# Layer 2's projection of per-layer inputs, computed between the input and the output product of the recurrence

## The chip, the cores and the metric

The kernel runs on one core of one Trainium2 chip. The metric is the device time of one execution in microseconds (us). Before the change it is 1843.87 us, the median of 3 runs (1843.35 to 1846.43).

## The reference, cut to what matters

One inference step of a 4-layer trunk for 256 prompt tokens and 8 sample tokens (T = 264 columns in the kernel), model width 1024. Layer 0 and 3 mix tokens by a state-space scan, layer 1 by block-sparse attention, layer 2 by a gated linear recurrence (RG-LRU). Each layer ends in the same way:

```python
hn = rmsnorm(h, W['norm_mlp'][i])
h = h + jnp.square(jax.nn.relu(hn @ W['mlp_w_up'][i])) @ W['mlp_w_down'][i]
gate = jax.nn.sigmoid(rmsnorm(h, W['norm_ple'][i]) @ W['ple_w_gate'][i])
h = h + (p[i] @ W['ple_w_proj'][i]) * gate
```

`p[i]` is an input with 256 features per token. So `p[i] @ W_proj` needs nothing that the layer computes. In layer 2 the mixer is

```python
gate_br, x_br = jnp.split(xn @ w_in, 2, axis=-1)
# x_br: causal conv, then two block-diagonal gate products with sigmoid -> a, u
h = a_t * h + u_t                      # scan over the tokens
y = gelu(gate_br) * hs ; out = y @ w_out
```

## The kernel before, in words

Activations lie channel-major: 8 tiles of 128 channels by 264 tokens. A product with a weight matrix runs in chunks of 1024 x 256 weights. SP loads a chunk into one of four buffers (`raw`), ScalarE copies it to the high half (`whi`, fp32r), VectorE subtracts to get the low half (`wlo`), and TensorE does 48 products for it (2 column tiles x 8 input tiles x 3 products: L565 to L567, high x high, low x high, high x low) into PSUM pair `G[0]` or `G[1]`. The split of a chunk is done two chunks ahead, in the engines' loops over the chunks (`split`): ScalarE's waits until TensorE has done the chunk whose buffer it takes (`s_mm`), VectorE's waits for ScalarE's (`s_hi`), TensorE waits for VectorE's (`s_lo`). The order on every engine is written out by hand; waits are on semaphores.

Layer 2 has the stages lru_in (8 chunks), lru_out (4), up (16), down (16) and gate (4).

In lru_in (`lru`), TensorE does after the first chunk the transposes of the recurrence's states (`states`, bank 2, which is the first half of PSUM pair `A[1]`), copied out by ScalarE (L1452, L1453, `s_lTe`). After chunks 2 to 5 it does the block-diagonal products of `gates` into `A[0]` and `A[1]` (L978, L979). ScalarE does tanh (L1414), exp, sqrt (L1438) and, at the end, gelu of the gate branch (L1426, four pairs of tiles) and the high halves of the mixer's output (`out_high`, L1443). VectorE evicts, convolves, scans (L2516), multiplies with the gelu (`gated`, L2523) and makes the low halves (`out_low`, L2527), which start the first chunk of lru_out. Between that chunk and the second, TensorE transposes the last rows of the recurrence (`rows`).

In `mlp_ple`, GpSimd loads p (`prow`, `prow8`) and the projection's weights (`wp`) at the start of up (L1849 to L1851). Between up and down, TensorE transposes p with six transposes into `A[0]` (shown by the line of the helper `tr`, L524), and VectorE copies it to `pT` (L2597). In the gate, TensorE projects in four groups `proj(u)` of four fp32 products each (L1050, two instruction records each), into `A[0]` and `A[1]` in turn: group 0 before the first chunk, 1 after the second, 2 after the third and 3 before the last. For each pair of tiles VectorE evicts the gate (`t1`, L2616), ScalarE takes tanh (L1530), VectorE multiplies with the projection from PSUM (L2621), adds to `h` (L2624), applies the next norm's gains (L1982), does the split of a chunk and the next layer's low half (L1992).

Of the kernel before, what the change touches and what calls it, by code (L numbers as in the profile page):

```python
# [27 lines left out]
P = 128  # L28
D = 1024
KT = D // P  # L30
# [51 lines left out]
def build_trunk(nc, t_in, t_out):  # L82
# [3 lines left out]
    with ctx:  # L86
# [3 lines left out]
        def sem(name):  # L90
            return ctx.enter_context(nc.semaphore(name))
# [146 lines left out]
        mpl2, _ = row(x1 + 5120, [("pT", [P, 2, T]), ("t1", [P, 2, T])])  # L238
        mpl.update(mpl2)
        ml.update(mrl)  # L240
        ml.update(mpl)
        aH, aL = ml["aH"], ml["aL"]

# [42 lines left out]
        s_sout = [sem(f"s_sout{b}") for b in range(2)]  # L286
        s_gsq, s_gq = sem("s_gsq"), sem("s_gq")
        s_dt7 = sem("s_dt7")
        s_dtr, s_dtd, s_gr, s_gb = sem("s_dtr"), sem("s_dtd"), sem("s_gr"), sem("s_gb")
        s_yz, s_gv, s_gs, s_yn, s_yh, s_mixh, s_mixl = (  # L290
            sem("s_yz"), sem("s_gv"), sem("s_gs"), sem("s_yn"), sem("s_yh"), sem("s_mixh"), sem("s_mixl"))
# [228 lines left out]
        def _(pe):  # L520
# [443 lines left out]
            def lru():  # L964
                def states():
                    pe.wait_ge(s_lld, 16 * 4)
                    for k in range(KT):
                        tr(bank[2][:, k * 24:(k + 1) * 24], L["lcst"][:, k * P:(k + 1) * P], 24)
                    for k in range(KT):
                        t_ = tr(bank[2][:, 192 + k * 8:200 + k * 8], L["lst"][:, k * P:(k + 1) * P], 8)  # L970
                    t_.then_inc(s_lT, 1)
                def gates(n):

                    pe.wait_ge(s_lc, n + 1)
                    pe.wait_ge(s_lpool, n // 2 + 1)
                    if n >= 2:
                        pe.wait_ge(s_lth, n - 1)
                    mm(A[n % 2][:, 0, 0:T], L["wax"][:, n, :], L["xc"][:, n, :], start=True, stop=True)  # L978
                    mm(A[n % 2][:, 1, 0:T], L["wax"][:, 8 + n, :], L["xc"][:, n, :], start=True, stop=True).then_inc(s_lg, 1)  # L979

                def after_in(it, u):
                    r = it * 4 + u
                    if r == 0:
                        states()
                    if 2 <= r < 6:
                        gates(2 * r - 4)
                        gates(2 * r - 3)
                project(stage[2, "lru_in"], xH, xL, norm=6, after=after_in, peel=True)

                def rows(it, u):  # L990

                    if u:
                        return
                    pe.wait_ge(s_lth, KT)
                    for k in range(KT):
                        tr(A[0][0:LAST, k // 4, (k % 4) * P:(k % 4 + 1) * P], L["XR"][:, k, 256:256 + LAST], P)
                    for k in range(KT):
                        t_ = tr(A[1][0:9, k // 4, (k % 4) * P:(k % 4 + 1) * P], L["hs"][:, k, 255:T], P)
                    t_.then_inc(s_loT, 1)
                project(stage[2, "lru_out"], lo_["oH"], lo2["oL"], after=rows, pairs=mix_count(1))  # L1000

            def mlp_ple(i):
                late_q = 16 * (i // 3)

                def spread_up(it, u):
                    k = SPREAD_UP.get(4 * it + u)
                    if k is None:
                        return
                    if k == 2:
                        pe.wait_ge(s_std, 3 * i + 2)  # L1010
                    pe.wait_ge(s_add, late_q + 2 * (k - 1))
# [6 lines left out]
                pe.wait_ge(s_ple, 48 * (i + 1))  # L1018
                pe.wait_ge(s_std, 3 * i + 2)
                for k in range(2):  # L1020
                    for c in range(2):
                        tr(A[0][:, k, c * P:(c + 1) * P], ml["prow"][:, c, k * P:(k + 1) * P], P)
                    t_ = tr(A[0][:, k, SEQ:T], ml["prow8"][:, k * P:(k + 1) * P], NB)
                t_.then_inc(s_pT, 1)

                def acts(u):
                    if u < 4:
                        pe.wait_ge(s_aL, 16 * i + 4 * (u + 1))
                def spread_down(it, u):
                    k = SPREAD_DOWN.get(8 * it + u)  # L1030
                    if k is None:
                        return
                    if k == 6:
                        pe.wait_ge(s_pTe, i + 1)
                    else:
                        pe.wait_ge(s_add, late_q + 12)
                    spread_b(k)
                project(stage[i, "down"], aH, aL, ready=acts, after=spread_down if i in SSD_LAYERS else None, peel=i in SSD_LAYERS)
                pe.wait_ge(s_pTe, i + 1)
                if i in SSD_LAYERS:  # L1040
                    pe.wait_ge(s_add, late_q + 16)

                def proj(u):
                    if u == 1:
                        pe.wait_ge(s_std, 3 * i + 3)
                    if u >= 2:
                        pe.wait_ge(s_pje, 4 * i + u - 1)
                    for m in range(2):
                        for k in range(2):
                            t_ = mm(A[(u + 1) % 2][:, m, 0:T], ml["wp"][:, k, (2 * u + m) * P:(2 * u + m + 1) * P],  # L1050
                                    ml["pT"][:, k, :], start=(k == 0), stop=(k == 1))
                    t_.then_inc(s_pj, 1)

                def before(u):
                    if u in (0, 3):
                        proj(u)

                def after(it, u):
                    if u in (1, 2):
                        proj(u)  # L1060
                project(stage[i, "gate"], pin["pH"], pin["pL"], norm=3 * i + 2, ready=before, after=after)

# [39 lines left out]
        def _(act):  # L1102
# [305 lines left out]
            def lru():  # L1408
# [36 lines left out]
                for u in range(4):  # L1445
                    split(st, 0, u)
                    if u == 0:
                        root(6)
                    first_tap(u)
                    if u == 0:  # L1450
                        act.wait_ge(s_lT, 1)
                        fn(L["lstT"][:], bank[2][:, 0:192].rearrange("p (k s) -> p k s", s=24), ACT.Copy)  # L1452
                        fn(L["lh0"][:], bank[2][:, 192:256].rearrange("p (k b) -> p k b", b=8), ACT.Copy).then_inc(s_lTe, 1)  # L1453
# [13 lines left out]
                one_decay(1)  # L1467
                root_of(0)
                root_of(1)
                for u in range(3):  # L1470
                    gelu(u)
                out_high(0)
                gelu(3)
                out_high(1)
                out_high(2)
                split(st, 1, 3)
# [9 lines left out]
            def mlp_ple(i):  # L1486
# [38 lines left out]
                for u in range(4):  # L1525
# [4 lines left out]
                    fn(ml["t1"][:], ml["t1"][:], ACT.Tanh, scale=0.5).then_inc(s_tg, 1)  # L1530
# [26 lines left out]
        def _(pool):  # L1557
# [259 lines left out]
            def lru():  # L1817
                c0 = stage[2, "lru_in"]["c0"]
                XR, xc, lpr, lspre = L["XR"], L["xc"], L["lpr"], L["lspre"]

                def by_channel(lo, n):
                    return colB[:, lo:lo + n].unsqueeze(2).to_broadcast([P, n, NB])
                pool.wait_ge(s_lTe, 1)
# [22 lines left out]
            def mlp_ple(i):  # L1846
                pool.wait_ge(s_stored, i + 1)
                pool.wait_ge(s_ev, stage[i, "up"]["c0"])
                pool.dma_start(ml["wp"][:], t_in["ple_w_proj"][i].rearrange("(k p) n -> p k n", p=P)).then_inc(s_ple, 16)  # L1849
                pool.dma_start(ml["prow"][:], t_in["p_prompt"][i][0].rearrange("(c t) d -> t c d", c=2)).then_inc(s_ple, 16)  # L1850
                pool.dma_start(ml["prow8"][:], t_in["p_sample"][i].rearrange("b s d -> (b s) d")).then_inc(s_ple, 16)  # L1851
                c0 = stage[i, "up"]["c0"]

                def act_square(r, b):
# [63 lines left out]
        def _(dve):  # L1918
# [662 lines left out]
            def mlp_ple(i):  # L2581
# [14 lines left out]
                dve.wait_ge(s_pT, i + 1)  # L2596
                V.tensor_copy(ml["pT"][:], A[0][:, :, 0:T]).then_inc(s_pTe, 1)  # L2597

                def down(r, p):
                    V.tensor_tensor(ml["t1"][:], G[p][:, :, 0:T], bc(rstd[:], 2), ALU.mult).then_inc(s_ev, 1)  # L2600
                    dve.drain()
                    hr = h[:, ds(r * 2, 2), :]
                    V.tensor_tensor(hr, hr, ml["t1"][:], ALU.add)
# [6 lines left out]
                t1 = ml["t1"]  # L2610
                for r in range(4):
                    if r == 0:
                        split(st, 0, r)
# [4 lines left out]
                        low(3 * i + 3, r - 1)  # L2618
                    dve.wait_ge(s_tg, 4 * i + r + 1)
                    dve.wait_ge(s_pj, 4 * i + r + 1)  # L2620
                    V.scalar_tensor_tensor(t1[:], t1[:], 1.0, A[(r + 1) % 2][:, :, 0:T], ALU.add, ALU.mult).then_inc(s_pje, 1)  # L2621
                    dve.drain()
                    hr = h[:, 2 * r:2 * r + 2, :]
                    V.scalar_tensor_tensor(hr, t1[:], 0.5, hr, ALU.mult, ALU.add)  # L2624
# [53 lines left out]
```

## Time and profile before

| what | value |
|---|---|
| median of 3 runs | 1843.87 us |
| profiled execution: own time, span | 1844.22 us, 1842.6 us |
| mean granted TensorE clock | 0.962 |
| busy: TensorE, VectorE, ScalarE, GpSimd | 93%, 70%, 53%, 30% of the span |
| lru_in | TensorE 1007.4 to 1064.3 us |
| lru_out starts | 1074.5 us |
| gate of layer 2 | TensorE 1293.6 to 1325.3 us |

Times in the views are microseconds from the span's start. The chain of waits is followed back from the last instruction: at each step to what released it, or to the instruction before it on its engine. A line with square brackets tells how long the engine sat idle before the instruction, and what ended it. PEclk 1.00 is the granted clock of 2.4 GHz, 0.50 that of 1.2 GHz. Matmul records overlap, since they are pipelined; the step from one start to the next tells what one costs.

### The profile page before, as it was taken

Reading aid. Unit: us, or ns where it says so; the run is one execution under the profiler, and the core shown is the slowest. Engines: PE = TensorE matmul, PEld = TensorE weight load, DVE = VectorE, ACT = ScalarE, POOL = GpSimd, SP = SyncE. Lnnn points to the kernel's source line nnn. Section 1 sums busy time; section 2 is a strip of 40 time slices with the busy share of each in tenths; the row PEclk is TensorE's granted clock in tenths of the full one; section 3 lists DMA queues with packets and bytes.
Section 4 is the critical chain, followed back from the end, with each engine's and each line's share of the span. In section 5 each row is a group of like instructions: output and inputs, shape, how many; then the busy total and the mean of one; then the engine's idle time right before and its main releaser. Section 6 shows DMA issues by size and latency. Waiting matters only on the chain.

```text
span 1842.6 us, 35255 instructions
## 1 busy us (share of the span) xinstructions
PE 1710.4 (93%) x13391; PEld 1604.9 (87%) x13391; DVE 1298.7 (70%) x2622; ACT 979.0 (53%) x1768; POOL 556.2 (30%) x547
## 2 busy tenths in 40 slices
PE   7998989999999467899999979999999988999998
PEld 6998779999998323699999979999999977999997
DVE  6987977666677786455556885554789799776565
ACT  4465646764445675255334655533455655667443
POOL 2502324541221434144112124411241133355211
PEclk9999999999999676999999989999999999999999
DMA  7766368886688999665555436555458755688750
GB/s 224 211 201 222 123 196 253 247 275 210 200 295 284 346 329 411 239 203 181 170 182 163 159 106 212 181 175 174 136 160 251 229 164 164 206 256 276 237 199 25
DMA packets 292434, 390.51 MB, mean 212 GB/s; under 512 B 9162, under 2 KB 259218, under 8 KB 292198
## 3 DMA queue, kind: packets, MB, share of 16 engines
q1 hardware_dynamic: 254884, 254.90, 43.6%
q0 software_dynamic: 37232, 133.63, 21.0%
q8 instruction: 88, 1.44, 0.3%
q14 instruction: 54, 0.44, 0.1%
q10 hardware_dynamic: 176, 0.09, 0.0%
HBM read 365.96 MB, written 23.22 MB: 211 GB/s over the span
## 4 chain that ended last, share of the span: by engine, by line
PE 69%; DVE 15%; ACT 5%; issue 4%; DMA 2%; DVEq 2%; POOL 2%; POOLq 1%; ACTq 0%; SPq 0%
PE G L565 21%; PE G L566 20%; PE G L567 20%; DVE wlo L1927 4%; ACT whi L1114 2%; PE A L1050 2%; PE A L524 1%; PE A L899 1%; DMA pg<-in_cache_k 1%; DVE xbc L2111 1%; DVE pg L2328 1%; DVE stz L2000 1%; DVE stx L2173 1%; DVE stz L2173 1%; DVE pg L2326 1%
## 5 line engine op out<-in xcount | busy, mean ns | idle before, releaser
L1927 DVE TENSOR_TENSOR wlo<-raw,whi 128x2048 fp32r<-128x2048 f32 x234 | 545.9, 2333 | 278.0 <-ACT whi L1114 277.7
L1114 ACT ACTIVATE whi<-raw 128x2048 fp32r<-128x2048 f32 x234 | 447.8, 1914 | 502.8 <-PE G L567 498.6
L565 PE MATMUL G<-xH,whi 128*128 128x264 f32 x2112 | 605.4, 287 | 8.4 <-DVE wlo L1927 4.4
L566 PE MATMUL G<-xH,wlo 128*128 128x264 f32 x2112 | 599.2, 284 | 0.0
L567 PE MATMUL G<-xL,whi 128*128 128x264 f32 x2112 | 599.0, 284 | 0.0
L565 PEld LDWEIGHTS G<-xH,whi 128*128 128x128 f32 x2112 | 398.7, 189 | 20.8 <-DVE wlo L1927 7.4
L566 PEld LDWEIGHTS G<-xH,wlo 128*128 128x128 f32 x2112 | 399.1, 189 | 0.1
L567 PEld LDWEIGHTS G<-xL,whi 128*128 128x128 f32 x2112 | 396.8, 188 | 0.0
L565 PE MATMUL G<-aH,whi 128*128 128x264 f32 x1024 | 292.6, 286 | 7.4 <-DVE wlo L1927 7.4
L566 PE MATMUL G<-aH,wlo 128*128 128x264 f32 x1024 | 290.8, 284 | 0.0
L567 PE MATMUL G<-aL,whi 128*128 128x264 f32 x1024 | 290.7, 284 | 0.0
L1858 POOL TENSOR_TENSOR ac<-rl 128x528 f32<-128x528 f32 x64 | 163.6, 2556 | 170.9 <-ACT rl L1495 170.8
L565 PEld LDWEIGHTS G<-aH,whi 128*128 128x128 f32 x1024 | 193.5, 189 | 10.0 <-DVE wlo L1927 8.5
L566 PEld LDWEIGHTS G<-aH,wlo 128*128 128x128 f32 x1024 | 193.7, 189 | 0.0
L567 PEld LDWEIGHTS G<-aL,whi 128*128 128x128 f32 x1024 | 192.7, 188 | 0.0
L1579 POOL TENSOR_TENSOR sums<-h 128x528 f32<-128x528 f32 x24 | 37.4, 1560 | 235.1 <-DVE xg L1982 235.1
L1338 ACT ACTIVATE pg<-pg 128x128 f32<-128x128 f32 x256 | 75.7, 297 | 39.1 <-DVE pg L2326 38.6
L2111 DVE SCALAR_TENSOR_TENSOR xbc<-T,colC,xbc 128x256 f32<-128x256 f32 x192 | 89.5, 506 | 7.5 <-ACT xbc L1205 2.3
L2589 DVE TENSOR_TENSOR aL<-ac,aH 128x528 fp32r<-128x528 f32 (+1 forms) x64 | 45.3, 708 | 61.7 <-POOL ac L1858 61.0
L565 PE MATMUL G<-yH,whi 128*128 128x264 f32 x256 | 74.1, 289 | 4.9 <-DVE yL L2285 4.7
L565 PE MATMUL G<-pH,whi 128*128 128x264 f32 x256 | 75.8, 296 | 0.0
L566 PE MATMUL G<-pH,wlo 128*128 128x264 f32 x256 | 72.7, 284 | 0.0
(487 smaller groups left out, 2920.6 us busy)
## 6 DMA issues: line engine op xcount, KB each, us to landing
raw<-in_mlp_w_up SPq DMA_DIRECT2D x64, 1024.0 KB, 5.8
raw<-in_mlp_w_down SPq DMA_DIRECT2D x64, 1024.0 KB, 5.2
raw<-in_ssd_w_in SPq DMA_DIRECT2D x48, 1024.0 KB, 5.5
pg<-in_cache_k POOLq DMA_DIRECT2D x64, 512.0 KB, 6.1
raw<-in_ssd_w_out SPq DMA_DIRECT2D x16, 1024.0 KB, 7.1
raw<-in_ple_w_gate SPq DMA_DIRECT2D x16, 1024.0 KB, 5.2
stz<-in_state_ssd POOLq DMA_DIRECT2D x28, 512.0 KB, 6.5
raw<-in_moba_w_qkv SPq DMA_DIRECT2D x12, 1024.0 KB, 9.7
```

Source lines behind the costliest of these rows:

```text
L565: mm(o, whi[u % 2][:, k, w], act_h[:, x, :], start=first, stop=False)
L566: mm(o, wlo[u % 2][:, k, w], act_h[:, x, :], start=False, stop=False)
L567: done = mm(o, whi[u % 2][:, k, w], act_l[:, x, :], start=False, stop=last)
L1050: t_ = mm(A[(u + 1) % 2][:, m, 0:T], ml["wp"][:, k, (2 * u + m) * P:(2 * u + m + 1) * P], ml["pT"][:, k, :], start=(k == 0), stop=(k == 1))
L1114: fn(whi[u % 2][:], raw[(u + 2) % 4][:], ACT.Copy).then_inc(s_hi, 1)
L1338: f = fn(pg[f"pg{j}"][:, hh, :], pg[f"pg{j}"][:, hh, :], ACT.Copy, accum_out=ms[f"sq{n % 2}"][:, j, hh:hh + 1])
L1579: gp.tensor_tensor(hh2, hr, hr, ALU.mult)
L1858: gp.tensor_tensor(ml[f"ac{b}"][:], ml[f"rl{b}"][:], ml[f"rl{b}"][:], ALU.mult).then_inc(s_ac, 1)
L1927: V.tensor_tensor(wlo[u % 2][:], raw[(u + 2) % 4][:], whi[u % 2][:].bitcast(F32), ALU.subtract).then_inc(s_lo, 1)
L2111: f = V.scalar_tensor_tensor(o, T_[:, t, k:k + SEQ], colC[:, q, ds(tile + k * CT, 1)], o, ALU.mult, ALU.add)
L2173: f = V.tensor_tensor_reduce(state[k][:, t, :], state[k][:, t, :], cB[k % 2][:, t // 2, :], 1.0, 0.0, ALU.mult, ALU.add, ys[:, t, k:k + 1])
L2589: V.tensor_tensor(aL[:, ds(r * 2, 2), :], ml[f"ac{b}"][:], aH[:, ds(r * 2, 2), :].bitcast(F32), ALU.subtract).then_inc(s_aL, 1)
```

## The change

In layer 2 alone, p and the projection's weights are loaded by GpSimd at the start of the recurrence, into other places in SBUF (`prow2`, `prow82`, `wpp`, the last in four blocks, one for each group). The six transposes go into PSUM pair `A[1]` after the second chunk of lru_in, behind a wait for `s_lTe` and for all four DMAs; ScalarE copies them to `pT2` after its second convolution tap, and the second of the `gates` products waits for that copy. After lru_in, TensorE does the four groups of products into `A[0]` and `A[1]` in turn, and ScalarE copies each to SBUF (`pre`), the first copy ahead of the gelus, the others among them. `rows` waits for the last copy. The seam between up and down of layer 2 holds no transposes any more and its gate no projection; VectorE reads `pre` instead of PSUM. `t1` of layer 2 moves to another place in SBUF, since `pre` lies where it was. The other layers stay as they are, but for a count in a wait of layer 3.

```diff
+        pre = at("pre", [P, KT, T], x1)
+        wpp = at("wpp", [P, 4, 2, 2 * P], x1 + 2 * TILE_B)
...
@@ TensorE, lru: gates, after_in
+                    if n == 1:
+                        pe.wait_ge(s_pTe, 3)
...
+                    if r == 1:
+                        pe.wait_ge(s_lTe, 1)
+                        pe.wait_ge(s_ple, 48 * 2 + 64)
+                        for k in range(2):
+                            for c in range(2):
+                                tr(A[1][:, k, c * P:(c + 1) * P], prow2[:, c, k * P:(k + 1) * P], P)
+                            t_ = tr(A[1][:, k, SEQ:T], prow82[:, k * P:(k + 1) * P], NB)
+                        t_.then_inc(s_pT, 1)
...
                 project(stage[2, "lru_in"], xH, xL, norm=6, after=after_in, peel=True)
+                pe.wait_ge(s_lth, KT)
+                for u in range(4):
+                    if u >= 2:
+                        pe.wait_ge(s_pre, u - 1)
+                    for m in range(2):
+                        for k in range(2):
+                            t_ = mm(A[u % 2][:, m, 0:T], wpp[:, u, k, m * P:(m + 1) * P], pT2[:, k, :], start=(k == 0), stop=(k == 1))
+                    t_.then_inc(s_pj, 1)
...
-                    pe.wait_ge(s_lth, KT)
+                    pe.wait_ge(s_pre, 4)
@@ TensorE, mlp_ple: the transposes stand under "if i != 2" now, and proj
-                    if u in (0, 3):
+                    if i != 2 and u in (0, 3):
                         proj(u)
...
-                    if u in (1, 2):
+                    if i != 2 and u in (1, 2):
                         proj(u)
@@ ScalarE, lru
+                    if u == 1:
+                        act.wait_ge(s_pT, 3)
+                        fn(pT2[:], A[1][:, :, 0:T], ACT.Copy).then_inc(s_pTe, 1)
...
+                def kept_pair(u):
+                    act.wait_ge(s_pj, 8 + u + 1)
+                    fn(pre[:, 2 * u:2 * u + 2, :], A[u % 2][:, :, 0:T], ACT.Copy).then_inc(s_pre, 1)
+                kept_pair(0)
                 for u in range(3):
                     gelu(u)
+                kept_pair(1)
                 out_high(0)
                 gelu(3)
+                kept_pair(2)
+                kept_pair(3)
                 out_high(1)
@@ GpSimd, lru: the loads (those of mlp_ple stand under "if i != 2" now)
+                pool.wait_ge(s_xl, 28)
+                pool.dma_start(prow2[:], t_in["p_prompt"][2][0].rearrange("(c t) d -> t c d", c=2)).then_inc(s_ple, 16)
+                pool.dma_start(prow82[:], t_in["p_sample"][2].rearrange("b s d -> (b s) d")).then_inc(s_ple, 16)
+                for k in range(2):
+                    pool.dma_start(wpp[:, :, k, :], t_in["ple_w_proj"][2][k * P:(k + 1) * P, :].rearrange("p (u n) -> p u n", u=4)).then_inc(s_ple, 16)
@@ VectorE, mlp_ple: pT's copy stands under "if i != 2" now
-                    V.scalar_tensor_tensor(t1[:], t1[:], 1.0, A[(r + 1) % 2][:, :, 0:T], ALU.add, ALU.mult).then_inc(s_pje, 1)
+                    V.scalar_tensor_tensor(t1[:], t1[:], 1.0, pre[:, 2 * r:2 * r + 2, :] if i == 2 else A[(r + 1) % 2][:, :, 0:T], ALU.add, ALU.mult).then_inc(s_pje, 1)
```

## Rows read from the trace of the kernel before

**Rows 1.** The page: the chain that ended last, shares of the span by engine.

```profile
PE 69%; DVE 15%; ACT 5%; issue 4%; DMA 2%; DVEq 2%; POOL 2%; POOLq 1%; ACTq 0%; SPq 0%
```

**Rows 2.** Busy time by stretch, recurrence; columns: engines, PEclk, DMA share, GB/s.

```profile
1016.30:1064.20 47.90, 47.90 (x370) 46.78 (x368) 39.81 (x53) 33.76 (x45) 8.04 (x14) 1.00 0.47 155
...
1064.40:1074.50 10.10, 0.01 (x1) 0.04 (x1) 9.79 (x18) 5.11 (x7) 0.00 (x0) 0.65 0.00 0
...
1074.50:1077.70 3.20, 3.20 (x14) 3.20 (x15) 3.11 (x5) 2.36 (x3) 0.00 (x0) 0.50 0.00 0
```

**Rows 3.** The chain of waits, recurrence: start, us, what.

```profile
1058.64 1.92 ACT whi L1114
...
1062.84 2.06 ACT thr L1438 x2
...
1064.92 1.28 ACT L1426
...
1066.21 1.70 ACT Gt L1426 x3
...
1067.99 1.26 DVE xc L2523
...
1074.49 0.56 PE G L565
```

**Rows 4.** Timeline of TensorE, seam of layer 2: start, us, engine, line, operation.

```profile
1196.07 1.06 PE L524 MATMUL A<-ident,prow 128*128 128x128 f32 x6
```

**Rows 5.** Timeline of TensorE, gate of layer 2.

```profile
1293.61 1.95 PE L1050 MATMUL A<-pT,wp 128*128 128x264 f32 x8
...
1315.53 3.93 PE L1050 MATMUL A<-pT,wp 128*128 128x264 f32 x16
...
1319.10 0.48 PE L565 MATMUL G<-pH,whi 128*128 128x264 f32 x1
```

**Rows 6.** Timeline of ScalarE, gate of layer 2.

```profile
1301.50 1.92 ACT L1114 ACTIVATE whi<-raw 128x2048 fp32r<-128x2048 f32 x1 [2.61 <-PE G L567]
```

**Rows 7.** Timeline of VectorE, gate of layer 2.

```profile
1298.91 2.41 DVE L1927 TENSOR_TENSOR wlo<-raw,whi 128x2048 fp32r<-128x2048 f32 x1 [0.93 <-ACT whi L1114]
...
1303.45 2.29 DVE L1927 TENSOR_TENSOR wlo<-raw,whi 128x2048 fp32r<-128x2048 f32 x1 [2.12 <-ACT whi L1114]
...
1315.07 2.29 DVE L1927 TENSOR_TENSOR wlo<-raw,whi 128x2048 fp32r<-128x2048 f32 x1
...
1325.29 0.71 DVE L2616 TENSOR_TENSOR t<-G,rstd 128x528 f32<-128x528 f32 x1 [1.87 <-PE G L567]
```

**Rows 8.** Busy time by stretch, around three short idle times of TensorE.

```profile
230.80:233.30 2.50, 0.00 (x0) 0.01 (x1) 2.42 (x8) 2.18 (x4) 1.65 (x3) 1.00 0.17 52
...
234.80:238.10 3.30, 3.30 (x13) 2.21 (x12) 2.99 (x8) 0.38 (x1) 0.00 (x0) 0.50 0.00 0
...
1251.90:1255.30 3.40, 3.40 (x18) 3.40 (x18) 1.92 (x1) 0.00 (x0) 0.00 (x0) 0.51 0.77 257
...
1446.40:1448.30 1.90, 0.00 (x0) 0.00 (x0) 1.90 (x2) 1.90 (x4) 0.00 (x0) 1.00 0.00 0
...
1448.50:1452.00 3.50, 3.50 (x30) 3.31 (x29) 2.14 (x2) 3.50 (x5) 0.55 (x1) 1.00 0.68 191
```

**Rows 9.** Timeline of GpSimd, layer 2.

```profile
1022.78 1.34 POOL L1825 TENSOR_TENSOR lpr<-lstT,colB 128x64 f32<-128x64 f32 x3 [8.98 <-ACT lh L1453]
...
1106.69 0.75 POOL L1849 DMA_DIRECT2D wp<-in_ple_w_proj  x1
```

**Rows 10.** Timeline of TensorE, end of the second 48 products of lru_in.

```profile
1022.09 0.28 PE L567 MATMUL G<-xL,whi 128*128 128x264 f32 x1
```

**Rows 11.** Timeline of ScalarE, start of lru_in.

```profile
1022.49 0.21 ACT L1453 ACTIVATE lh<-A 128x64 f32<-128x64 f32 x1
```

**Rows 12.** The tile prow (p of a layer): its DMAs, issue to landing.

```profile
DMA to landing us min/median/max: 4.8/6.5/8.9
```

**Rows 13.** Timeline of ScalarE, end of up of layer 2.

```profile
1198.08 0.59 ACT L1495 ACTIVATE rl<-G 128x528 f32<-128x528 f32 x1
```

More of the change, by code:

```diff
@@ L240, in build_trunk, with t1_of @@
         ml.update(mrl)
+        pre = at("pre", [P, KT, T], x1)
+        wpp = at("wpp", [P, 4, 2, 2 * P], x1 + 2 * TILE_B)
+        prow2, prow82 = at("prow2", [P, 2, PLE], x1 + 13440), at("prow82", [NB, PLE], x1 + 13440 + 2048)
+        pT2 = at("pT2", [P, 2, T], x1 + 13440 + 3072)
+        t1_2 = at("t1_2", [P, 2, T], x1 + 9344)
+        def t1_of(i):
+            return t1_2 if i == 2 else ml["t1"]
         ml.update(mpl)
@@ L288, in build_trunk @@
         s_dt7 = sem("s_dt7")
+        s_pre = sem("s_pre")
         s_dtr, s_dtd, s_gr, s_gb = sem("s_dtr"), sem("s_dtd"), sem("s_gr"), sem("s_gb")
@@ L1017, in mlp_ple @@
                     pe.wait_ge(s_add, late_q + 10)
[L1018 to L1024, printed above, removed]
+                if i != 2:
+                    pe.wait_ge(s_ple, 48 * (i + 1) + (16 if i == 3 else 0))
+                    pe.wait_ge(s_std, 3 * i + 2)
+                    for k in range(2):
+                        for c in range(2):
+                            tr(A[0][:, k, c * P:(c + 1) * P], ml["prow"][:, c, k * P:(k + 1) * P], P)
+                        t_ = tr(A[0][:, k, SEQ:T], ml["prow8"][:, k * P:(k + 1) * P], NB)
+                    t_.then_inc(s_pT, 1)
                 def acts(u):
@@ L1529, in mlp_ple @@
                     act.wait_ge(s_ev, g0 + u + 1)
-                    fn(ml["t1"][:], ml["t1"][:], ACT.Tanh, scale=0.5).then_inc(s_tg, 1)
+                    fn(t1_of(i)[:], t1_of(i)[:], ACT.Tanh, scale=0.5).then_inc(s_tg, 1)
                     if u:
@@ L1819, in lru @@
                 XR, xc, lpr, lspre = L["XR"], L["xc"], L["lpr"], L["lspre"]
+                pool.wait_ge(s_xl, 28)
+                pool.dma_start(prow2[:], t_in["p_prompt"][2][0].rearrange("(c t) d -> t c d", c=2)).then_inc(s_ple, 16)
+                pool.dma_start(prow82[:], t_in["p_sample"][2].rearrange("b s d -> (b s) d")).then_inc(s_ple, 16)
+                for k in range(2):
+                    pool.dma_start(wpp[:, :, k, :], t_in["ple_w_proj"][2][k * P:(k + 1) * P, :].rearrange("p (u n) -> p u n", u=4)).then_inc(s_ple, 16)
                 def by_channel(lo, n):
@@ L1848, in mlp_ple @@
                 pool.wait_ge(s_ev, stage[i, "up"]["c0"])
-                pool.dma_start(ml["wp"][:], t_in["ple_w_proj"][i].rearrange("(k p) n -> p k n", p=P)).then_inc(s_ple, 16)
-                pool.dma_start(ml["prow"][:], t_in["p_prompt"][i][0].rearrange("(c t) d -> t c d", c=2)).then_inc(s_ple, 16)
-                pool.dma_start(ml["prow8"][:], t_in["p_sample"][i].rearrange("b s d -> (b s) d")).then_inc(s_ple, 16)
+                if i != 2:
+                    pool.dma_start(ml["wp"][:], t_in["ple_w_proj"][i].rearrange("(k p) n -> p k n", p=P)).then_inc(s_ple, 16)
+                    pool.dma_start(ml["prow"][:], t_in["p_prompt"][i][0].rearrange("(c t) d -> t c d", c=2)).then_inc(s_ple, 16)
+                    pool.dma_start(ml["prow8"][:], t_in["p_sample"][i].rearrange("b s d -> (b s) d")).then_inc(s_ple, 16)
                 c0 = stage[i, "up"]["c0"]
@@ L2595, in mlp_ple @@
                     decay()
-                dve.wait_ge(s_pT, i + 1)
-                V.tensor_copy(ml["pT"][:], A[0][:, :, 0:T]).then_inc(s_pTe, 1)
+                if i != 2:
+                    dve.wait_ge(s_pT, i + 1)
+                    V.tensor_copy(ml["pT"][:], A[0][:, :, 0:T]).then_inc(s_pTe, 1)
                 def down(r, p):
-                    V.tensor_tensor(ml["t1"][:], G[p][:, :, 0:T], bc(rstd[:], 2), ALU.mult).then_inc(s_ev, 1)
+                    V.tensor_tensor(t1_of(i)[:], G[p][:, :, 0:T], bc(rstd[:], 2), ALU.mult).then_inc(s_ev, 1)
                     dve.drain()
                     hr = h[:, ds(r * 2, 2), :]
-                    V.tensor_tensor(hr, hr, ml["t1"][:], ALU.add)
+                    V.tensor_tensor(hr, hr, t1_of(i)[:], ALU.add)
                 def late_part(it, u):
@@ L2609, in mlp_ple @@
                 st = stage[i, "gate"]
-                t1 = ml["t1"]
+                t1 = t1_of(i)
                 for r in range(4):
```

## The prediction

> **What bounds the kernel now.** I read the page first. TensorE carries 69% of the chain that ended last [rows 1], so an edit pays where it shortens TensorE's queue, or what TensorE waits for, at that place. The change works in three places of layer 2, and each has its own limit.
>
> The first is the recurrence. While the input product runs (1016.3 to 1064.2) TensorE is busy 47.90 of 47.90 us at full clock; then it has no product for 10.1 us, and the output product starts with the clock at 0.50 [rows 2]. The reader should see that the idle time is ScalarE's and VectorE's time, not free: the chain through it is a split (1058.64), two square roots, a table load of 1.28, three gelus, the gated product on VectorE and the first low half, and only then TensorE (1074.49) [rows 3]. A gelu that comes later moves all behind it.
>
> The second is the seam between up and down of layer 2, where six transposes of p stand in TensorE's queue. The third is the gate. There TensorE has no gap, but VectorE hardly has one either: per pair of tiles it does an eviction, a low half, two multiply-adds, two gains and a split.
>
> **The change, part by part.** Times are those of the profiled execution.
>
> *Seam.* The six transposes go from here: 1.06 us of a TensorE that has work on both sides [rows 4]. Taken as -1.06. VectorE's copy of pT goes too; nothing waited for it.
>
> *Gate.* Four groups of fp32 products go. Two of them cost 1319.10 - 1315.53 = 3.57, one 1.78, all four 7.1 [rows 5]: that is the end at which TensorE alone binds. The other end comes from VectorE. Without the first group the first 48 products end 1.78 earlier; ScalarE's split, which waited 2.61 for them, starts at 1299.7 and ends at 1301.6 [rows 6]. VectorE is still in the split before it until 1301.32, so its own starts at 1301.7 and not 1303.45: -1.7 [rows 7]. From there VectorE runs on almost without a wait to the split that starts at 1315.07 and ends at 1317.36; this ends at 1315.66 now. It makes the low half for the last 48 products, which therefore start at about 1315.75 and not 1319.10: -3.35, and not -7.1. TensorE's queue would have been ready sooner (the second 48 can't start before the split that ends at 1301.32, so they gain 0.5, and the third 0.5 + 1.78 = 2.3), so it now stands idle from 1313.2 to 1315.75, where it used to do two groups of fp32 products. The eviction at 1325.29 waited 1.87 for TensorE; VectorE was free at 1323.42, that is 1321.7 now, and TensorE delivers at 1321.9. Both meet, and -3.35 reaches the next layer.
>
> That new idle of 2.5 us has a price of its own. After an idle of 2.50 (230.8 to 233.3) the clock stood at 0.50 soon after, for more than 3 us; after one of 1.90 (1446.4) it stayed at 1.00; at the fall of 1251.9 it was 0.51 for 3.40, which is 3.4 x 0.49 = 1.67 of lost TensorE time [rows 8]. So 0 to 1.67 comes back out of the last 48 products. The nearest row is the idle of 2.50: I take 1.65. Gate: -1.7.
>
> *Start of the input product.* Four DMAs go onto GpSimd's queue after the layer's last low half; GpSimd was idle there for 8.98 up to 1022.78, and one issue takes 0.75 [rows 9], so its own work is not late. On SP's queue nothing moves. After its second 48 products TensorE now waits for ScalarE's copy of lh, because the transposes write the bank that this copy reads. The last of these products starts at 1022.09, the next would at 1022.21; the copy ends at 1022.49 + 0.21 = 1022.70 [rows 10, 11]: 0.5 of stall. Then come the six transposes, 1.06 as at the seam. TensorE has no idle in this stage that could take this up, and the chain leaves TensorE only at 1058.64, so +1.6 reaches the recurrence. Queued behind the waiting transposes are all further products of the stage. The same wait also asks for all four DMAs: the first issue can be at 1013.8, the fourth at about 1015.8, and the landing of such transfers took 4.8 to 8.9 us [rows 12]: 1020.6 to 1024.7. Before 1022.7 it is hidden, at the latest it costs 2.0 more. The median 6.5 gives 1022.3, so I take 0. ScalarE's copy of pT2 and the wait of the second gate product behind it fall into time in which ScalarE waits for TensorE (33.76 busy of 47.90 [rows 2]): 0.
>
> *Recurrence* (times without the shift of 1.6). The first group of products is in TensorE from 1064.2 and takes 1.95 [rows 5], so it is out at 1066.15. ScalarE now waits for it, ahead of the gelus, and copies 528 columns out of PSUM, 0.59 as for rl [rows 13]: 1066.8. Queued behind this wait are the table load and the gelus, and the gated product on VectorE waits for the second of them. The load, behind the copy in the program, ends at 1068.1; two gelus of 0.57 (1.70 for three) end at 1069.25. The gated product starts at 1069.35 and not at 1067.99: +1.36. If the load stands ahead of the copy, the second gelu ends at 1068.0 and nothing is lost: 0 to 1.36. The load in the trace belongs to the gelu's line, so I take 1.36. The other three copies stand between ScalarE's waits for VectorE: 0.
>
> The row shows the load at 1.28 with the gelu 0.01 behind it. The Trainium skill (ScalarE: Activation LUTs, What ACT_TABLE_LOAD costs) adds about 1.38 of drain to each switch of set; by the page the delay would be 2.7 and the whole sum 1.4 higher. The trace does not show it, and the measurement decides.
>
> *Output product.* The fourth group waits for the second copy (behind three gelus, 1070.5) and ends at about 1072.4; the output product starts at 1074.49 + 1.36 = 1075.85. The idle of 10.1 becomes one of 3.4. If the clock stays up, 3.2 us at 0.50 are saved, at best 1.6. An idle of 2.50 was enough for a fall, so I take 0.
>
> Sum: -1.06 - 3.35 + 1.65 + 1.6 + 1.36 = +0.2. The profiled execution took 1844.22 (span 1842.6 and 1.6 around it), so 1844.4; it lies 0.35 above the median of the runs, 1843.87. In the frame of the median: 1844.1.
>
> **Rivals.** *The clock stays up.* The filled idle time and the split second one never let the clock fall: for it speaks the idle of 1.90 without a fall, against it the one of 2.50 with one. Then 1.65 of the gate comes back, 1842.4, and up to 1.6 of the output product, 1840.8. The Trainium skill (TensorE: Matmul & The Clock Gate, Part 1) says that "the default state is throttled, and activity releases the throttle"; by that rule the products put into the idle time work for this rival, and the fall after idle time in the rows agrees with it.
>
> *TensorE binds the gate, and the recurrence hides all.* All 7.1 come out, and the gelu is not late: -7.1 - 1.06 + 1.6 = -6.6, so 1837.3. For it speaks that TensorE shows no gap in the gate; against it, that VectorE's split ends at 1317.36 with hardly a wait before it.
>
> *Slower: the four DMAs land late.* Place: the wait ahead of the transposes. From 1022.7 on each microsecond is paid in full; the weights of the input product are loaded at the same time, and the slowest row gives +2.0: 1846.1. From a landing at about 1026 on it would be slower by what can be measured.
>
> *The work is not hidden.* The later products and copies push the output product: one more group of 1.78 on the path gives 1845.9. Against it: 3.4 us of room before 1075.85.
>
> **How the numbers follow.** Forecast 0.45 (1842.8 to 1845.5 for itself, clock and DMA left to their bounds in part), clock up 0.25, TensorE-bound gate 0.10, late DMAs 0.15, not hidden 0.05. About 0.2% (3.7 us) is what a measurement of this kernel can tell from no change: under 1840.2 is faster, above 1847.6 slower. Under it lies the TensorE-bound gate and a little of the clock rival: 0.12. Above lies late landing together with one more fall of the clock (2.0 + 1.67 on 1844.1 = 1847.8): 0.06. The rest, 0.82, is no change. The range 1840.5 to 1847.0 leaves these two tails out.
>
> **What would show it.** Right: TensorE idle for about 2.5 us in the gate until a low half of VectorE; a gap of some 0.5 us and six transposes after the second 48 products; the gated product 1.4 us later against the end of the input product. Wrong: a gate without a gap on TensorE, gelus that start right after the square roots, a wait on a DMA ahead of the transposes, or full clock throughout.

## The result, and the profile of the changed kernel

The changed kernel took 1851.07 us (median of 6 runs, 1847.10 to 1852.76), the kernel before 1843.7 (6 runs, 1842.09 to 1848.13): a ratio of 1.0029, 95% interval [1.0017, 1.0041]. Measured again as e0_after it took 1848.86 (11 runs) against 1845.5 (35 runs): 1.0018 [1.0008, 1.0028]. So the change makes the kernel slower: by 5.3 and 3.3 us by these ratios, by 7.4 and 3.4 us between the medians. The forecast was 1844.1 with a range of 1840.5 to 1847.0 and no change as its likeliest case; the time lies above the range. The second, larger measurement puts it only just above: 3.4 us on the 1843.87 from which the prediction starts are 1847.2.

The page of the changed kernel, the chain that ended last, answers to [rows 1]:

```profile
PE 62%; DVE 15%; issue 9%; ACT 5%; DMA 3%; POOL 2%; DVEq 2%; POOLq 1%; ACTq 0%; SPq 0%
```

TensorE still carries the chain; 7 points left PE, 5 came to issue (time in which an engine waited for nothing that the profile shows) and 1 to DMA. A share over the whole span doesn't tell where, so the rest is read stage by stage. The table gives steps between starts of TensorE's instructions, in us, each from one profiled execution.

| step of layer 2 | before | after | predicted difference | measured |
|---|---|---|---|---|
| lru_in, from the states' transposes to its last product | 48.85 | 53.80 | +1.6 | +4.95 |
| from there to the output product | 10.43 | 11.80 | +1.36 | +1.37 |
| first chunk of the output product | 7.38 | 7.44 | 0 | +0.06 |
| seam between up and down | 1.11 | 0.12 | -1.06 | -0.99 |
| down, from its first product to its last | 96.43 | 94.78 | no term | -1.65 |
| gate, from the last product of down | 31.48 | 29.65 | -1.7 | -1.83 |

Two lines are off. In down, the fall of the clock at 1251.9 [rows 8] did not come in this execution; nothing of the change lies there. The other is the first line, and it is the one that costs. The timeline of TensorE in the changed kernel shows it at the start of lru_in (columns: start, us, engine, line, operation, out<-in, count, idle before and what ended it):

```profile
1019.88 0.28 PE L576 MATMUL G<-xL,whi 128*128 128x264 f32 x1
1022.27 1.09 PE L533 MATMUL A<-ident,prow 128*128 128x128 f32 x6 [2.12 <-DMA wpp<-in_ple_w_proj]
1023.29 0.39 PE L574 MATMUL G<-xH,whi 128*128 128x264 f32 x1
```

TensorE stood for 2.12 us, and it was not ScalarE's copy of lh that ended the wait, as the sum had it, but the second half of the projection's weights. ScalarE's timeline shows that the copy was ready long before:

```profile
1020.28 0.21 ACT L1484 ACTIVATE lh<-A 128x64 f32<-128x64 f32 x1
```

It ends at 1020.49, 0.49 behind the place where the next product would have started (1020.00), which is the 0.5 of the prediction; the transposes start at 1022.27, 1.78 later. They take 1.02 to the next product, as at the seam [rows 4]. The DMA issues of 1010 to 1030 say why (columns: what, queue, count, KB each, median us from issue to landing); here is the kernel before:

```profile
raw<-in_lru_w_in SPq DMA_DIRECT2D x3, 1024.0 KB, 5.7
```

and here the changed one, for the same stretch:

```profile
raw<-in_lru_w_in SPq DMA_DIRECT2D x3, 1024.0 KB, 9.0
wpp<-in_ple_w_proj POOLq DMA_DIRECT2D x2, 512.0 KB, 6.7
prow<-in_p_prompt POOLq DMA_DIRECT2D x1, 256.0 KB, 2.9
prow<-in_p_sample POOLq DMA_DIRECT2D x1, 8.0 KB, 2.5
```

The two halves of the weights landed after 5.6 and 7.8 us, and the two chunks of lru_in beside them after 9.0 and 9.1 instead of 5.7 and 5.8. p itself, which is all that the transposes read, was there after 2.9.

The table of stretches of the changed kernel answers to [rows 8] (columns as in [rows 2]):

```profile
1017.90:1020.20 2.30, 2.25 (x19) 2.05 (x17) 1.03 (x3) 1.13 (x3) 0.00 (x0) 1.00 1.07 371
1020.20:1022.20 2.00, 0.00 (x0) 0.00 (x0) 1.90 (x4) 2.00 (x3) 1.32 (x3) 1.00 1.05 339
1024.30:1027.70 3.40, 3.40 (x17) 3.40 (x17) 3.33 (x5) 1.11 (x3) 2.83 (x4) 0.50 0.31 80
1075.20:1078.50 3.30, 0.00 (x0) 0.00 (x0) 3.17 (x7) 0.80 (x2) 0.00 (x0) 1.00 0.00 0
1078.90:1082.30 3.40, 3.40 (x18) 3.40 (x17) 2.91 (x5) 2.86 (x3) 0.00 (x0) 0.50 0.00 0
1314.80:1317.20 2.40, 0.00 (x0) 0.00 (x0) 2.40 (x3) 1.18 (x2) 0.87 (x1) 1.00 0.00 0
1317.90:1321.30 3.40, 3.40 (x18) 3.40 (x17) 3.23 (x6) 2.59 (x3) 0.54 (x1) 0.50 0.79 228
```

Two things are to be seen. From 1017.9 to 1022.2 the DMA share is full (1.05 to 1.07) at 340 to 370 GB/s, with the weights and two chunks under way together. And the idle of 2.0 (second line) is followed by 3.4 us at half the clock (third line), as the idle of 3.3 in the recurrence and that of 2.4 in the gate are. So the wait cost 1.8 beyond the 0.5, and the fall of the clock behind it 0.5 x 3.4 = 1.7 more: with the predicted 1.6 that is 5.1, near the 4.95 of the table.

The recurrence, timeline of ScalarE:

```profile
1068.89 0.61 ACT L1503 ACTIVATE pre<-A 128x528 f32<-128x528 f32 x1 [1.25 <-PE A L1014]
1069.52 1.28 ACT L1454 ACT_TABLE_LOAD   x1
1070.82 1.71 ACT L1454 ACTIVATE Gt<-Gt 128x528 f32<-128x528 f32 x3
```

and of VectorE behind it:

```profile
1072.09 1.26 DVE L2568 TENSOR_TENSOR xc<-Gt,hs 128x1056 f32<-128x1056 f32 x1 [1.44 <-ACT Gt L1454]
```

The copy of the first kept products stands ahead of the table load, and the gated product waits 1.44 for the second gelu, which is the mechanism of the prediction. The gate, timeline of TensorE:

```profile
1317.30 0.39 PE L574 MATMUL G<-pH,whi 128*128 128x264 f32 x1 [2.55 <-DVE wlo L1972]
```

The idle of 2.5 us ahead of the last 48 products is there, ended by VectorE's low half.

### The profile page after: what moved, and what is told of

It reads as the page before. It is cut to its first block, busy times and chain, and to the rows that moved or that the text cites. A ratio compares the mean times of both kernels' runs of the same rounds, so it can differ in the third digit from the quotient of the medians.

```text
span 1845.4 us, 35261 instructions
## 1 busy us (share of the span) xinstructions
PE 1709.7 (93%) x13391; PEld 1605.7 (87%) x13391; DVE 1296.7 (70%) x2621; ACT 981.3 (53%) x1773; POOL 551.7 (30%) x548
## 3 DMA queue, kind: packets, MB, share of 16 engines
q8 instruction: 88, 1.44, 0.3%
## 4 chain that ended last, share of the span: by engine, by line
PE 62%; DVE 15%; issue 9%; ACT 5%; DMA 3%; POOL 2%; DVEq 2%; POOLq 1%; ACTq 0%; SPq 0%
PE G L574 19%; PE G L575 18%; PE G L576 18%; DVE wlo L1972 4%; ACT whi L1142 2%; PE A L533 1%; PE A L908 1%; DMA pg<-in_cache_k 1%; PE A L1078 1%; DVE stz L2218 1%; DVE xbc L2156 1%; PE G L533 1%; DVE stx L2218 1%; DVE stz L2045 1%; PE A L612 1%
```

## The experiments

The theory after the result: the transposes wait for the weights, which they don't read, and the weights land late because they share the DMA engines with lru_in's chunks. Rivals: the +1.36 of the gelus, or the new order in lru_in whatever it waits for, or something outside layer 2. The edits are shown in part; "..." stands for the lines between and behind.

**e0_after** is the changed kernel, unedited, as the base of the series.

> The changed kernel again, for a second execution's profile. Theory L (TensorE waits after the second 48 products of lru_in for the projection's weights, and the clock falls in that wait): the wait ahead of the six transposes is there again, 2 us or more, with the clock at half rate behind it, and lru_in from the last of the second 48 products to its end takes about 47 us or more against 42.0 before; time 5 to 7 us over the kernel before. Theory G (the gelu behind the first kept copy is the main cost): 1.4 us there, and lru_in within 44. Theory C (nothing but falls of the clock elsewhere): the wait is under 1 us this time, and the time within 3 us of the kernel before.

Measured 1848.86, 1.0018 [1.0008, 1.0028], 3.4 us over the kernel before and not the 5 to 7 that theory L had. Its profile has the same wait and, other than above, no fall of the clock behind it. TensorE's timeline, and the stretch after it:

```profile
1024.27 1.09 PE L533 MATMUL A<-ident,prow 128*128 128x128 f32 x6 [2.03 <-DMA wpp<-in_ple_w_proj]
```

```profile
1022.20:1024.20 2.00, 0.04 (x1) 0.00 (x0) 1.84 (x4) 2.00 (x4) 1.32 (x3) 1.00 1.05 338
1024.30:1030.00 5.70, 5.70 (x45) 5.32 (x45) 5.51 (x9) 1.66 (x4) 4.47 (x7) 1.00 0.60 174
```

So lru_in is 52.18 here and 53.80 in the first profile, 3.33 and 4.95 more than before: the wait is in each profile of a kernel that waits for the weights, the 1.6 behind it is in one of three.

**e1_p_alone** lets the transposes wait for p's two loads alone; the weights get a semaphore of their own, waited for after lru_in.

```diff
-                        pe.wait_ge(s_ple, 48 * 2 + 64)
+                        pe.wait_ge(s_ple, 48 * 2 + 32)
...
                 pe.wait_ge(s_lth, KT)
+                pe.wait_ge(s_wpp, 32)
...
...
-                    pool.dma_start(wpp[:, :, k, :], ...).then_inc(s_ple, 16)
+                    pool.dma_start(wpp[:, :, k, :], ...).then_inc(s_wpp, 16)
```

> The transposes wait for the two loads of p alone; the two loads of the projection's weights count on a semaphore of their own, for which TensorE waits after lru_in. Theory L: the wait ahead of the transposes falls from about 2.1 us to 0.5 (ScalarE's copy of lh), no fall of the clock there, lru_in's end 1.6 to 3.4 us earlier; time 3 to 5 us under the changed kernel, so -1 to +2 us against the kernel before. Theory G: within 1 us of the changed kernel. A third way: p itself lands as late as the weights do (the four loads share the DMA engines with the 1 MB chunks of lru_in), then nothing changes.

Measured 1845.59, 0.9999 [0.9988, 1.0009]. TensorE's timeline:

```profile
1022.45 1.11 PE L533 MATMUL A<-ident,prow 128*128 128x128 f32 x6 [0.39 <-ACT lh L1485]
```

The wait for the DMA is gone, that for lh (0.39) is what stays, and lru_in is 1.70 longer than before: the +1.6 of the prediction. Against e0_after the median fell by 3.3 us, where the wait itself explains 1.6 (52.18 to 50.55). With this one edit the changed kernel is as fast as the kernel before. Theory G, by which it would have stayed within 1 us of the changed kernel, is out as the whole cause.

**e2_gelu_first** puts the copy of the first kept products behind the first three gelus, and leaves the wait of the changed kernel.

```diff
-                kept_pair(0)
                 for u in range(3):
                     gelu(u)
+                kept_pair(0)
                 kept_pair(1)
```

> ScalarE's first kept copy stands behind the first three gelus instead of ahead of them; nothing else. Theory G: 3 us or more under the changed kernel. Theory L: only the 1.36 us of the delayed gated product come back (the gated product starts right after the scan, as before), the wait at the transposes stays; time 1 to 2 us under the changed kernel.

Measured 1845.27, 1.0003 [0.9992, 1.0014]. The step from lru_in to the output product went from 11.80 to 10.44, which is that of the kernel before (10.43), while TensorE still waited 2.31 for the weights:

```profile
1022.74 1.08 PE L533 MATMUL A<-ident,prow 128*128 128x128 f32 x6 [2.31 <-DMA wpp<-in_ple_w_proj]
```

The copy ahead of the gelus was worth 1.36, as the prediction said, and nothing in the stage needed it there. The median fell by 3.6 us, more than the trace accounts for, as in e1_p_alone. By its time alone this run is what theory G expected (3 us or more) and not theory L (1 to 2 us): the kernel is level with the kernel before although the wait is still in it. So neither theory carries the whole loss in time.

**e3_both** joins the two edits.

> Both edits of the two runs before. Theory L: their gains add, 4.5 to 6.5 us under the changed kernel, that is about 0 to 2 us under the kernel before (seam -1.1, gate -1.7 to -3.4, lru_in +1.6, nothing at the gelus). If falls of the clock elsewhere decide, no better than either alone.

Measured 1844.19 (1842.85 to 1845.25), 0.9992 [0.9983, 1.0001]. The steps are 50.55 and 10.44: in the trace the two repairs add up (3.0), and neither brings a new wait. In the medians they don't: 3.3 and 3.6 alone, 4.7 together. So the medians don't tell what each is worth; the traces tell what each is worth in its own step.

**e4_gate_alone** leaves layer 2's projection out of the kernel altogether: no loads, transposes, products or copies; GpSimd fills the kept tile with zeros. What is left is the relief at the seam and in the gate.

```diff
-                pool.dma_start(prow2[:], ...).then_inc(s_ple, 16)
-                pool.dma_start(prow82[:], ...).then_inc(s_ple, 16)
-                for k in range(2):
-                    pool.dma_start(wpp[:, :, k, :], ...).then_inc(s_ple, 16)
+                gp.memset(pre[:], 0.0).then_inc(s_pre, 1)
```

> The gate's and the seam's part alone: layer 2's projection is left out altogether (no loads, no transposes, no products, the kept tile is filled once by GpSimd), so what is read is what its removal from gate and seam is worth. If VectorE's split binds the gate (the prediction's step): TensorE idle for about 2.5 us ahead of the last 48 products, the gate 1.7 to 3.4 us shorter depending on the clock behind that idle, the seam 1.06 shorter; time 2.8 to 4.5 us under the kernel before. If TensorE binds it: no idle, 7.1 + 1.06 = 8.2 us under it.

Measured 1843.42, 0.9989 [0.9978, 0.9999]. The seam is 0.12, the gate 28.09 (before 31.48), so -0.99 - 3.39 = -4.4 and not -8.2. The median is 2.5 us under that of the kernel before, a little short of the 2.8 to 4.5 expected; its 10 runs spread over 1838.03 to 1845.99. TensorE's timeline in the gate:

```profile
1309.02 0.39 PE L574 MATMUL G<-pH,whi 128*128 128x264 f32 x1 [2.52 <-DVE wlo L1940]
```

Without any work of the projection in the kernel the idle ahead of the last 48 products is the same 2.5: VectorE binds the gate, and the rival in which TensorE does is out. In this execution the clock did not fall behind the idle, in the changed kernel's it did; 29.65 - 28.09 = 1.56 is what that fall is worth.

**e5_split_early** (on e3_both) does the split for the last 48 products ahead of the second pair's eviction and tanh, to close that idle.

```diff
+                    if i == 2 and u == 1:
+                        split(stage[i, "gate"], 0, u)
                     act.wait_ge(s_ev, g0 + u + 1)
...
+                    if i == 2 and r == 1:
+                        split(st, 0, r)
```

> On e3_both: in layer 2's gate, ScalarE and VectorE do the split for the last 48 products ahead of the second pair's eviction and tanh, not behind its adds. If that split makes TensorE's idle of 2.5 us: the idle goes, the clock stays up in the gate, and the last 48 products start 2 us or more earlier. What then ends the gate is VectorE's unchanged sum of work: 1.5 us gained against e3_both (the fall of the clock), 0 if TensorE's idle only moves behind the products.

Measured 1847.12, 1.0003 [0.9992, 1.0015]: missed. An idle of 2.40 stayed where it was, and a second one of 2.14 came up ahead of the next layer. VectorE's timeline:

```profile
1312.40 2.29 DVE L1976 TENSOR_TENSOR wlo<-raw,whi 128x2048 fp32r<-128x2048 f32 x1 [3.06 <-ACT whi L1143]
```

VectorE now waited 3.06 for ScalarE's half, which stands on ScalarE behind the high half and the squares of the first pair. VectorE's earlier place was worth nothing here, since its releaser on ScalarE still came late.

**e6_other_bank** (on e3_both) puts the transposes into the other PSUM pair, so that they need not wait for the copy of lh.

```diff
-                        pe.wait_ge(s_lTe, 1)
+                        pe.wait_ge(s_std, 7)
...
-                                tr(A[1][:, k, c * P:(c + 1) * P], prow2[:, c, k * P:(k + 1) * P], P)
+                                tr(A[0][:, k, c * P:(c + 1) * P], prow2[:, c, k * P:(k + 1) * P], P)
...
```

> On e3_both: the transposes go into PSUM pair A[0], which ScalarE's copy of the states does not read, and wait for the square root instead. If the 0.5 us ahead of them is ScalarE's copy, it goes, and lru_in is 0.5 us shorter than in e3_both; if p's own landing were behind it (2.5 to 3.0 us after its issue), nothing changes. Time 0.3 to 0.7 us under e3_both, which these runs hardly tell apart; the trace does.

Measured 1844.18, 0.9993 [0.9984, 1.0001]. TensorE's timeline:

```profile
1021.82 0.28 PE L576 MATMUL G<-xL,whi 128*128 128x264 f32 x1
1021.94 1.06 PE L533 MATMUL A<-ident,prow 128*128 128x128 f32 x6
```

The gap is gone, and lru_in is 49.95: 1.10 over the kernel before, the six transposes and nothing else. So both halves of the prediction's +1.6 are now shown apart, 0.6 for lh and 1.1 for the transposes. The median stands where e3_both's does; 0.6 us can't be told by it.

**e7_all** joins e5_split_early's edit and e6_other_bank's.

> Both edits on e3_both together: 1 to 2.5 us under e3_both, so 2.5 to 4 us under the kernel before. The rival: VectorE's order in the gate then holds back the next layer's first low halves, and it is no better than e3_both.

Measured 1845.38, 0.9998 [0.9988, 1.0008]; the two idles of e5_split_early are there again (2.40 and 2.13), and it is no faster than e3_both, as its rival had it.

**e8_weights_later** (on e6_other_bank) issues the weights' two loads some 23 us later on GpSimd's queue, behind the fourth pair's conv step.

> The second recipe of the transposes (p's two loads alone waited for, another PSUM bank, kept products behind the first three gelus), with one edit: GpSimd issues the two loads of the projection's weights behind the fourth pair's conv step, some 16 us later than at the stage's start. Theory (the weights' halves and lru_in's own 1 MB chunks share the DMA engines, and each makes the other land late): the chunks issued at the start of lru_in land 5.6 to 6 us after issue again, as in the kernel before (9.0 to 9.1 with the weights beside them), p's loads land in 2.5 to 3, the weights' halves in at most 6. Nothing on TensorE waits for either by then, so lru_in stays at 50.0 us and the time within 1.3 us of the same kernel with the early loads. Rival (the late landing is the loads' own, for their rows of 264 elements in four places): the weights' halves still take 5.6 to 7.8 us, and the chunks' landing doesn't change. Second rival: the loads take conv's share of GpSimd at a worse place, and the first gated product comes later by up to 2 us: 1 to 2 us slower.

Measured 1844.36, 0.9989 [0.9981, 0.9998]. Its DMA issues of 1010 to 1030:

```profile
raw<-in_lru_w_in SPq DMA_DIRECT2D x3, 1024.0 KB, 6.3
prow<-in_p_prompt POOLq DMA_DIRECT2D x1, 256.0 KB, 3.0
prow<-in_p_sample POOLq DMA_DIRECT2D x1, 8.0 KB, 2.6
```

With the weights away, the same two chunks of lru_in land after 6.3 and 7.1 and not after 9.0 and 9.1, though not after the 5.7 and 5.8 of before; p's loads are still beside them. In their new place the weights' halves took 4.3 and 7.4, and the chunk of lru_out that is issued behind them 8.2 instead of 5.1. So it is shown twice that the weights make the chunks beside them late. The other half of the theory, that the chunks make the weights late, is not: the last half took nearly as long as at the stage's start (7.4 against 7.7 to 8.0; at most 6 was expected), again with a chunk beside it, and no run has it alone. Nothing waited for either by then, and the time is that of e6_other_bank.

**e9_split_at_once** (on e6_other_bank) moves both halves of the split: ScalarE's directly behind the first pair's tanh, VectorE's ahead of the second pair's eviction.

```diff
+                    if i == 2 and u == 0:
+                        split(stage[i, "gate"], 0, 1)
...
+                    if i == 2 and r == 1:
+                        split(st, 0, r)
...
```

> The second recipe of the transposes, with one edit in layer 2's gate: ScalarE takes its high part of the second pair directly behind the first pair's tanh, and VectorE its low part ahead of that pair's eviction, so that neither stands behind work of the first pair. Theory (the idle of 2.5 us ahead of the gate's last 48 products is VectorE's and ScalarE's order, not the sum of their work): the idle is under 0.6 us, the gate's products end up to 2.0 us earlier than with the order as it was, and the clock doesn't fall behind them: 1.0 to 2.5 us faster than that kernel. Rival (VectorE's sum of evictions, squares and low parts binds the stage): the idle moves to the next layer's first chunk or stays within the gate, and the time is within 0.6 us of that kernel.

Measured 1842.73, 0.9984 [0.9974, 0.9994]. The idle ahead of the last 48 products is gone and the gate's products end 2.81 earlier (25.28 against 28.09). But TensorE's timeline goes on with

```profile
1315.69 0.29 PE L576 MATMUL G<-pL,whi 128*128 128x264 f32 x1
1319.23 0.39 PE L574 MATMUL G<-xH,whi 128*128 128x264 f32 x1 [3.25 <-DVE wlo L1976]
```

The next layer starts 28.82 behind the last product of down, in e6_other_bank 28.36: the idle moved to the next layer's first chunk, and 0.46 was lost on the way. The rival holds: VectorE's sum binds the stage. The time doesn't follow this: it is 1.6 below e8_weights_later's on the same chip. The intervals of the two overlap, and in the profiled execution the clock fell in fewer places of the next layer (at 1484.8, where e6_other_bank's fell at 1347.1, 1446.1, 1483.7 and 1497.3). Whether the order or chance did this, these runs don't settle. Of the kernels that do the whole work, this one and e8_weights_later have an interval below 1, and this one is the fastest that was run, some 3 us below the kernel before (0.16%).

## Why the prediction was wrong

**The step that failed** is the landing of the four DMAs, in the part on the input product. The prediction bounded it by 0 and +2.0 from [rows 12] and took the median, 6.5, which gave 0. Measured was a landing of 7.8 for the last half, and a cost of +1.6 to +1.9: lru_in took 52.18 in e0_after and 52.45 in e2_gelu_first, against 50.55 in e1_p_alone. The rival "four DMAs land late" is what happened, at its place and near its upper price. Two parts make it up: the fourth load was issued at 1014.3, which is 1016.5 in the times of the kernel before and not 1015.8 (0.7), and the last half landed after 7.8 and not 6.5 (1.3). The second part is the choice of the median. The loads of the weights themselves have the same median in the kernel before (tile `wp`: 5.4, 6.5, 7.8), so a nearer tile would not have helped; the slow end of either row would. These loads are issued in a stretch in which SP refills `raw`. [Rows 2] had a DMA share of 0.47, which is the mean of a whole stage. The DMA engines of the kernel before in 40 slices of 1010 to 1030 (tenths of their time, and GB/s) show what the mean hid:

```profile
DMA  6200000000000087899999899993100000000005
GB/s 211 59 0 0 0 0 0 0 0 0 0 0 0 0 127 131 297 381 389 389 369 270 305 385 375 369 305 100 35 0 0 0 0 0 0 0 0 0 18 121
```

From 1017 to 1023 they were at seven tenths and more before a load was added. And the prediction itself noted that the transposes wait for all four loads, without asking which of them they read.

This step alone does not take the time out of the range: 1844.1 + 1.6 to 1.9 is 1845.7 to 1846.0.

**The second term that was missed** hangs on it: the wait is an idle of 2 us, and the prediction counted a fall of the clock behind the idle it foresaw in the gate, but none behind this one. In the profiled execution it cost 1.6; in e0_after's and e2_gelu_first's it did not come. With it the sum is at 1847.3 to 1847.6, above the range. How often that fall comes is not shown: three profiles have the wait. The list of executions gives no clear answer. Span times (1 - granted clock) is on average 65.8 +- 0.7 us in e0_after (11 runs) and 62.6 +- 0.6 in e3_both (11 runs), 3.2 +- 0.9 of the 4.8 us between the means of the two kernels (1848.9 and 1844.1), which would speak for the clock. But the kernel before, 2.8 us faster in the mean than e0_after, has 66.7 +- 0.4 (35 runs). The count takes in half clock while TensorE has no product: 0.35 x 10.1 = 3.5 us of it lie in the idle of [rows 2]. So it does not tell how much of the loss is clock.

**The gelus**: +1.36 predicted, +1.37 measured, and e2_gelu_first took back 1.36. The Trainium skill (ScalarE: Activation LUTs, What ACT_TABLE_LOAD costs) would have made it 2.7, as an estimate, by a drain of about 1.38 at a switch of set; the trace shows the load at 1069.52 for 1.28 and the gelu at 1070.82, 0.02 behind it. The measurement decides: no drain here.

**Transposes and lh**: +1.6 predicted, +1.70 (e1_p_alone).

**Seam**: -1.06 predicted, -0.99 measured; nothing took its place.

**Gate**: -3.35 predicted, -3.39 where the clock stayed up; with the fall -1.7 predicted, -1.83 measured. The idle of 2.5 and its end by VectorE's low half were foreseen, and e4_gate_alone and e9_split_at_once show that VectorE is the bound.

**Output product**: 0 predicted, +0.06 measured in the first profile. The idle became 3.47 and the clock fell again at 1078.9, so the rival in which the filled idle keeps the clock up did not come about in the changed kernel. By the Trainium skill (TensorE: Matmul & The Clock Gate, Part 1) activity releases the throttle; what TensorE did in the first half of the idle did not keep the clock up for the products after the second half. In the versions from e5_split_early to e9_split_at_once that idle is 2.2, and the chunk took 6.61 without a fall: 0.77 less than before, and not the 1.6 of the prediction's bound. The length of the idle does not decide it: in e2_gelu_first and e3_both it is 2.2 too, and the clock fell (1076.1 and 1075.8). And where the output product has no fall, down has one again (at 1249 to 1252, 96.3 us), while in the five profiles with the fall in the output product down has none (94.7 to 94.8). Each of these ten profiles has one of the two falls; the kernel before and e4_gate_alone, where the idle of 10 us stays empty, have both.

**The sum.** Without the falls of the clock the steps give +3.33 + 1.37 - 0.99 - 3.39 = +0.3, where the prediction's, without them, give +1.6 + 1.36 - 1.06 - 3.35 = -1.45; the 1.8 between them is the DMA. With its falls, the table adds up to +1.9 for layer 2, and e0_after has +1.1; the spans of the two profiled executions are 2.9 and 3.1 above that of the kernel before. So the rival "something outside layer 2" holds for 1.0 to 1.9 us of them. The input product of layer 3 took 159.7 and 157.9 us instead of 156.3, with two falls of the clock and one, where the kernel before had none; in the first profile the layers ahead of lru_in were 2.2 shorter. The same step takes 159.7 in e4_gate_alone and 159.8 in e6_other_bank, whose medians are not above that of the kernel before, so nothing here shows that the change brings these falls. The profiles are of one execution each, the first one the fastest of its six, and the traces don't close the gap to the medians. So the miss is shown in part: the wait for the weights (+1.6 to +1.9), which e1_p_alone takes away, and, in a single execution, the fall behind it (+1.6). What else makes up the 3.4 and 7.4 us between the medians stays open.

## What to carry to other kernels

A transfer that is added into a stretch with its own weight traffic is priced by the loaded end of the rows, not by their median, and the transfers beside it are priced again too; look at the DMA share in windows of 2 us. The share alone does not give the landing: in the kernel before, a 1 MB load of weights issued at 1106.7 landed after 5.4 us at shares of 0.6 to 1.0. When work is moved, each wait is asked what the instruction behind it reads: here two of four loads were enough, which was 1.6 us of the trace (the median fell by 3.3). And where an engine's sum binds a stage (VectorE in the gate), closing an idle of another engine by reordering moved it to the next seam.

## What the runs showed of the hardware

Two 512 KB loads with 1 MB chunks beside them: 5.6 and 7.8 us to landing for the loads, 9.0 and 9.1 instead of 5.7 and 5.8 for the chunks, at a DMA share of 1.05. An idle of TensorE of about 2 us is followed by 3.4 us at half the clock in one execution and by none in another of the same kernel (2.12 with, 2.03 without). In the gate an idle of 2.52 is followed by a fall in e3_both and by none in e4_gate_alone and e6_other_bank. A fall cost 1.5 to 1.7 us in lru_in, in down and in the gate, and 0.8 in the first chunk of the output product (7.44 against 6.61). The profile of the kernel before has 20 idles of TensorE of 1.8 us and more, and its 35 executions spread over 1840.2 to 1851.3; how much of that spread is falls is not shown. A term of 1.6 us is thus seen in a trace long before it is seen in a median.
